# Adding the SSD skip on VectorE and GpSimd, and centring RWKV's output instead of its values

**Profile.** One profiled execution on the slowest core, in us unless ns is written; L12 is line 12 of the kernel. 1 busy time (PEld: TensorE's weight loads), 2 busy tenths in 40 slices (PEclk: granted clock), 3 DMA queues, 4 the chain that ended last, 5 costly groups with the idle time before them and its releaser, 6 DMA issues.

```text
span 1941.5 us, 29831 instructions
## 1 busy us (share of the span) xinstructions
PE 1770.4 (91%) x12438; PEld 1271.5 (65%) x12438; DVE 917.8 (47%) x1344; ACT 672.9 (35%) x950; POOL 499.5 (26%) x362
## 2 busy tenths in 40 slices
PE   5989999999769999999999589889997979969998
PEld 2889997795534444444444366668885749958887
DVE  4286623677712112121222665464456775765553
ACT  3454347442301112111111344444334443334342
POOL 1268887100133445454453100000000001400000
PEclk9999999999879999999999788889998989999999
DMA  8545551166599998979888532155444500023442
GB/s 357 183 151 181 195 178 63 66 239 255 237 426 423 419 381 326 393 297 421 354 333 350 205 110 107 55 200 189 180 181 144 194 22 25 4 87 147 180 178 102
DMA packets 64970, 414.41 MB, mean 213 GB/s; under 512 B 20612, under 2 KB 20628, under 8 KB 24528
## 3 DMA queue, kind: packets, MB, share of 16 engines
q0 software_dynamic: 37808, 218.05, 27.9%
q1 hardware_dynamic: 26624, 192.95, 26.6%
q10 hardware_dynamic: 416, 1.66, 0.2%
HBM read 550.99 MB, written 2.10 MB: 285 GB/s over the span
## 4 chain that ended last, share of the span: by engine, by line
PE 78%; DVE 9%; DMA 6%; ACT 3%; issue 3%; POOL 1%; DVEq 0%; POOLq 0%; ACTq 0%
PE ps L1063 12%; PE ps L804 10%; PE ps L805 10%; PE ps L806 10%; PE ps L1082 6%; PE ps L842 4%; PE ps L840 4%; PE ps L841 4%; PE ps L1096 3%; PE ps L858 2%; PE ps L1429 2%; PE ps L1049 1%; DMA ring<-in_moe_dn,arena 1%; DMA spare<-in_moe_gu,arena 1%; DMA arena<-in_moe_dn,arena 1%
## 5 line engine op out<-in xcount | busy, mean ns | idle before, releaser
L805 PE MATMUL ps<-ring_lo,arena_r 128*128 128x512 f32 x888 | 355.0, 400 | 0.0
L1063 PE MATMUL ps<-arena 128*32 128x512 f32 (+2 forms) x832 | 244.3, 601 | 6.9 <-DMA spare<-in_moe_gu,arena 4.2
L804 PE MATMUL ps<-arena_r 128*128 128x512 f32 x528 | 211.3, 400 | 9.7 <-DVE arena_r L2227 9.7
L842 PE MATMUL ps<-arena_r,ring_lo 128*128 128x256 f32 x768 | 217.5, 283 | 0.0
L806 PE MATMUL ps<-arena_r 128*128 128x512 f32 x528 | 207.4, 393 | 0.0
L1063 PE MATMUL ps<-ring,arena 128*32 128x512 f32 (+2 forms) x560 | 201.7, 601 | 3.0 <-DMA ring<-in_moe_gu,arena 1.0
L805 PEld LDWEIGHTS ps<-ring_lo,arena_r 128*128 128x128 f32 x888 | 171.0, 193 | 35.6
L2201 DVE TENSOR_TENSOR ring_lo<-ring,arena_r 128x2048 fp32r<-128x2048 f32 x66 | 150.7, 2291 | 77.5 <-ACT arena_r L1617 77.3
L1617 ACT ACTIVATE high<-ring 128x2048 fp32r<-128x2048 f32 x62 | 118.6, 1917 | 125.7 <-PE ps L840 64.8
L840 PE MATMUL ps<-arena_r,high 128*128 128x256 f32 x528 | 148.9, 282 | 3.0 <-DVE ring_lo L2201 1.3
L2573 DVE SCALAR_TENSOR_TENSOR arena<-ps,arena 128x256 f32<-128x256 f32 x38 | 18.4, 484 | 280.7 <-ACT arena L1741 280.7
(11 more groups left out here) (457 smaller groups left out, 3627.1 us busy)
## 6 DMA issues: line engine op xcount, KB each, us to landing
ring<-in_weights SPq DMA_DIRECT2D x183, 1024.0 KB, 4.8
arena<-in_ln POOLq DMA_DIRECT2D x2, 1024.0 KB, 7.4
arena<-in_lora POOLq DMA_DIRECT2D x1, 1152.0 KB, 5.4
arena<-in_x POOLq DMA_DIRECT2D x1, 1024.0 KB, 12.3
h_rows<-arena ACTq DMA_DIRECT2D x1, 1024.0 KB, 12.7
arena<-in_bands POOLq DMA_DIRECT2D x1, 1024.0 KB, 11.7
arena<-in_rw_kk_ka POOLq DMA_DIRECT2D x2, 512.0 KB, 7.4
arena<-in_rw_w0a POOLq DMA_DIRECT2D x1, 1024.0 KB, 4.8
```

The lines of the kernel that those rows point to most:

```text
L804: head = pe.matmul(dst, hi, w, start=start, stop=False, skip_group_check=True)
L805: pe.matmul(dst, hi, rest, start=False, stop=False, skip_group_check=True)
L842: mm = pe.matmul(dst, rest, hi[:, k, :], start=False, stop=(k == count - 1))
L1063: mm = pe.matmul(pb("moe", mu("gu", i))[at, :], x_cols[:, k, at], gu_w[s % SETS][:, k * 512:(k + 1) * 512], start=(k == 0), stop=(k == KC ...
```

**Timings so far.**

| | before |
|---|---|
| time, median of 3 runs | 1945.72 us (1943.3 to 1946.19) |
| profiled execution, its own time | 1943.3 us |
| its span in the profile | 1941.5 us |
| TensorE busy | 1770.4 us (91%) |
| VectorE busy | 917.8 us (47%) |
| ScalarE busy | 672.9 us (35%) |
| GpSimd busy | 499.5 us (26%) |
| chain that ended last | PE 78%, DVE 9%, DMA 6%, ACT 3%, issue 3%, POOL 1% |

**Reference program.**

```python
def ssd_chunked(xg, dt, A, Bg, Cg):            # 2 chunks of 128 tokens, 8 groups of 4 heads of 64
    X = (xg * dt[..., None]).reshape(b, nc, l, g, r, p)
    ...
    scores = CB[:, :, :, None] * Lmat
    y_diag = jnp.einsum("bcgrls,bcsgrp->bclgrp", scores, X)
    states = jnp.einsum("bclgn,bclgrp->bcgrpn", Bc, X * decay_states[..., None])
    ...
    y_off = jnp.einsum("bclgn,bcgrpn->bclgrp", Cc, prev) * out_decay[..., None]
    return (y_diag + y_off).reshape(b, s, g, r, p)

y = y + ssd_D.reshape(G, R)[:, :, None] * xg
y = gated_rmsnorm(y.reshape(b, s, SSD_INNER), z, ssd_norm_w)     # y * silu(z), then a norm by group

def _rwkv7_step(state, inp):                   # 16 heads of 64, 256 tokens
    r_t, w_t, k_t, v_t, a_t, b_t = inp
    sa = jnp.einsum('bhvk,bhk->bhv', state, a_t)
    state = (state * w_t[:, :, None, :] + sa[..., None] * b_t[:, :, None, :]
             + v_t[..., None] * k_t[:, :, None, :])
    return state, jnp.einsum('bhvk,bhk->bhv', state, r_t)

mean = jnp.mean(y, axis=-1, keepdims=True)
var = jnp.mean(jnp.square(y - mean), axis=-1, keepdims=True)
y = ((y - mean) * lax.rsqrt(var + GN_EPS)).reshape(b, s, d) * ln_w + ln_b
bonus = jnp.sum(rh * kh * r_k, axis=-1, keepdims=True) * vh
y = y + bonus.reshape(b, s, d)
```

**Modification.** In SSD, ScalarE's skip and TensorE's identity product are taken out, and each of the four diagonal products becomes a group of its own. In the first chunk VectorE makes D * x in `y_part` and adds it to the diagonal part out of PSUM, then multiplies by the gate in a pass of its own; before, it multiplied by the gate while it read PSUM. In the second chunk GpSimd makes D * x, and VectorE adds it to the carried part. In RWKV, v is no longer centred, GpSimd no longer adds the mean to the bonus, and VectorE subtracts the mean of each head from each tile of the output y before the squares. ScalarE's level copies of the second pair of quads change their order, and `round_tile("rw_o", 0)` comes after them.

```diff
@@ -562,8 +562,6 @@
         chunk_s = [ap.rearrange("p (h n) -> p h n", n=HD)
                    for ap in (buf(1)[:, D:D + 512], buf(1)[:, D + 512:2 * D], buf(8)[:, 0:512])]
 
-        v_mean = sml("dt", 32)
-
         def by64(c):
             return slice(CH * c, CH * c + CH)
 
@@ -681,7 +679,13 @@
                     x_dt(q + 1)
                 if q < 14:
                     decay_operand(q + 2)
-            pool.wait_ge(sem("ssd_y"), GROUPS)
+                if t == 0:
+                    continue
+                if q >= 2:
+                    pool.wait_ge(sem("ssd_y"), q - 1)
+                pool_step(pool.tensor_tensor(heads(y_part[:, q % 2, :]), heads(xs_tok[:, t, g * 256:(g + 1) * 256]),
+                                             row_heads(row1("D", HEADS), HD, g), ALU.mult), "ssd_skip")
+            pool.wait_ge(sem("ssd_y"), 16)
             full(pool, "sc_out", 7)
             all_read(pool, "ssd_out", 8)
             row(buf(7), a["ln1"]).then_inc(sem("ln_in"), 16)
@@ -773,7 +777,6 @@
             pool.wait_ge(sem("bonus"), 1)
             all_read(pool, "g2", 4)
             pool_step(pool.tensor_tensor(heads(buf(11)), heads(buf(10)), spread(sml("dec", 32), HD), ALU.mult))
-            pool_step(pool.tensor_tensor(heads(buf(11)), heads(buf(11)), spread(v_mean, HD), ALU.add))
             pool_step(pool.tensor_tensor(tok(buf(11)), tok(buf(11)), rows(buf(12)[:, D:2 * D], NT), ALU.add))
             pool_step(pool.tensor_tensor(tok(buf(11)), tok(buf(11)), g_tok, ALU.mult))
             pool_step(pool.tensor_tensor(g_tok, g_tok, rows(buf(12)[:, 0:D], NT), ALU.mult), "y_parts")
@@ -1214,11 +1217,9 @@
                 pe.wait_ge(sem("ssd_scores"), q + 1)
                 claim(pe, "ssd", 4 * q + 2)
                 for h in range(HPG):
-                    pe.matmul(pb("ssd", 4 * q + 2)[:, h * HD:(h + 1) * HD], ssd_s[:, q % 2, h, :],
-                              ssd_xdt[:, q % 2, h * HD:(h + 1) * HD], start=(h == 0), stop=False, skip_group_check=True)
-                pe.wait_ge(sem("ssd_skip"), q + 1)
-                filled(pe.matmul(pb("ssd", 4 * q + 2)[:, 0:256], ident, y_part[:, q % 2, :], start=False, stop=True,
-                                 skip_group_check=True), "ssd", 4 * q + 2)
+                    mm = pe.matmul(pb("ssd", 4 * q + 2)[:, h * HD:(h + 1) * HD], ssd_s[:, q % 2, h, :],
+                                   ssd_xdt[:, q % 2, h * HD:(h + 1) * HD], start=True, stop=True)
+                filled(mm, "ssd", 4 * q + 2)
                 if t == 0:
                     if q == 0:
                         all_read(pe, "BT", 2)
@@ -1541,7 +1542,6 @@
 
             for q in range(2):
                 products(q)
-            pe.wait_ge(sem("v_centred"), 1)
             for q in range(2):
                 value_sums(q)
             for lv in range(6):
@@ -1812,47 +1812,26 @@
             for t in range(NT):
                 full(act, "dec", t)
                 step.read(fn(sml("dec", HEADS, t * HEADS), pb("dec", t)[:, 0:HEADS], ACT.Exp), "dec", t)
-            def gated_rows(q):
-
-                if q < GROUPS:
-                    was_read(act, "ssd", 4 * q + 2)
-                else:
-                    act.wait_ge(sem("ssd_y"), q - GROUPS + 1)
-
-            def skip(q):
-
-                t, g = q // GROUPS, q % GROUPS
-                if q >= 2:
-                    full(act, "ssd", 4 * (q - 2) + 2)
-                for h in range(HPG):
-                    ins = fn(y_part[:, q % 2, h * HD:(h + 1) * HD],
-                             xs_tok[:, t, g * 256 + h * HD:g * 256 + (h + 1) * HD], ACT.Copy,
-                             scale=row1("D", HEADS)[:, g * HPG + h:g * HPG + h + 1])
-                ins.then_inc(sem("ssd_skip"), 1)
-
             def square(q):
 
-                gated_rows(q)
+                act.wait_ge(sem("ssd_y"), q + 1)
                 step(fn(square_out, y_q[:, q, :], ACT.Square, accum_out=sml("sq", 1, q)))
 
-            skip(0)
             for q in range(16):
                 full(act, "ssd", 4 * q + 1)
                 step.read(fn(ssd_e[:, q % 2, :], pb("ssd", 4 * q + 1), ACT.Exp), "ssd", 4 * q + 1)
-                if q < 15:
-                    skip(q + 1)
                 if 1 <= q <= 8:
                     full(act, "ssd", 4 * q - 1)
                     step.read(fn(ssd_state[:, q - 1, :], pb("ssd", 4 * q - 1)[:, 0:256], ACT.Copy), "ssd", 4 * q - 1)
                 if q == 11:
                     round_tile("sc_out", 2, turn=True)
                 if q == 13:
-                    was_read(act, "ssd", 4 * (GROUPS - 1) + 2)
+                    act.wait_ge(sem("ssd_y"), GROUPS)
                     fn(rbuf(5), buf(11), ACT.Copy).then_inc(sem("scv_hi"), 1)
                 if q >= 2:
                     square(q - 2)
             square(14)
-            gated_rows(15)
+            act.wait_ge(sem("ssd_y"), 16)
             step(fn(square_out, y_q[:, 15, :], ACT.Square, accum_out=sml("sq", 1, 15)), "ssd_squares")
             partial_sums("gate1a", 0)
             root(16)
@@ -2064,14 +2043,11 @@
             for q in range(2):
                 level(2 + q, 0)
                 solved(q)
-            level(2, 1)
-            level(3, 1)
-            level(2, 2)
+            for lv in (1, 2, 3):
+                for q in (2, 3):
+                    level(q, lv)
             full(act, "rk", rk("yq", 1))
             round_tile("rw_o", 0)
-            level(3, 2)
-            level(2, 3)
-            level(3, 3)
             for q in (2, 3):
                 level(q, 4)
             root(16)
@@ -2406,16 +2382,20 @@
                 hs, cols = slice(g * HPG, (g + 1) * HPG), slice(g * 256, (g + 1) * 256)
                 if q < 15:
                     scores(q + 1)
+                rest = y_part[:, q % 2, :]
                 if t == 0:
-                    full(dve, "ssd", 4 * q + 2)
-                    step.read(tt(y_q[:, q, :], pb("ssd", 4 * q + 2)[:, 0:256], zs[:, t, cols], M), "ssd", 4 * q + 2)
-                    continue
-                was_read(dve, "dec", 1)
-                full(dve, "ssd", 4 * q + 3)
-                step.read(tt(heads(carried), heads(pb("ssd", 4 * q + 3)[:, 0:256]), spread(dec2[:, 1, hs], HD), M),
-                          "ssd", 4 * q + 3)
+                    step(tt(heads(rest), heads(xs_tok[:, 0, cols]), spread(row1("D", HEADS)[:, hs], HD), M))
+                else:
+                    dve.wait_ge(sem("ssd_skip"), q - 7)
+                if t == 1:
+                    was_read(dve, "dec", 1)
+                    full(dve, "ssd", 4 * q + 3)
+                    step.read(tt(heads(carried), heads(pb("ssd", 4 * q + 3)[:, 0:256]), spread(dec2[:, 1, hs], HD), M),
+                              "ssd", 4 * q + 3)
+                    step(tt(carried, rest, carried, A))
+                    rest = carried
                 full(dve, "ssd", 4 * q + 2)
-                step.read(tt(y_q[:, q, :], pb("ssd", 4 * q + 2)[:, 0:256], carried, A), "ssd", 4 * q + 2)
+                step.read(tt(y_q[:, q, :], pb("ssd", 4 * q + 2)[:, 0:256], rest, A), "ssd", 4 * q + 2)
                 step(tt(y_q[:, q, :], y_q[:, q, :], zs[:, t, cols], M), "ssd_y")
             dve.wait_ge(sem("scv_hi"), 1)
             step(tt(rbuf(11), buf(11), rbuf(5).bitcast(F32), S), "scv_lo")
@@ -2776,16 +2756,20 @@
             step(stt(out=buf(6), in0=buf(13), scalar=-1.0, in1=buf(6), op0=M, op1=M), "rw_tilde")
             step(tt(buf(3), buf(3), buf(5), M), "rw_tilde")
             step(tt(buf(9), buf(9), buf(5), M), "rw_tilde")
-            step(dve.tensor_reduce(sml("dec", 32), heads(spare[:, 1, :]), AX_X, A))
-            all_read(dve, "rw_v", 4)
-            step(dve.tensor_reduce(v_mean, heads(buf(10)), AX_X, A))
-            step(ts(v_mean, v_mean, 1.0 / HD, None, M))
-            step(tt(heads(buf(10)), heads(buf(10)), spread(v_mean, HD), S), "v_centred")
-            step(tt(v_mean, v_mean, sml("dec", 32), M), "bonus")
+            step(dve.tensor_reduce(sml("dec", 32), heads(spare[:, 1, :]), AX_X, A), "bonus")
             eye = const("eye", CH)
 
             def tile_heads(ap, t):
                 return heads(tok(ap)[:, t, :])
+
+            def tile_mean(t):
+
+                step(dve.tensor_reduce(sml("sq", 16, 16 * t), tile_heads(b14, t), AX_X, A))
+                step(ts(sml("sq", 16, 16 * t), sml("sq", 16, 16 * t), 1.0 / HD, None, M))
+
+            def tile_centred(t):
+
+                step(tt(tile_heads(b14, t), tile_heads(b14, t), spread(sml("sq", 16, 16 * t), HD), S))
 
             def tile_squares(t):
 
@@ -2882,6 +2866,8 @@
             level(2, 3)
             carried_out(0)
             level(3, 3)
+            tile_mean(0)
+            tile_centred(0)
             level(2, 4)
             tile_squares(0)
             level(3, 4)
@@ -2895,6 +2881,8 @@
                 chunk_maps(q)
             chain(2)
             carried_out(1)
+            tile_mean(1)
+            tile_centred(1)
             tile_squares(1)
```

**Estimate beforehand.** TensorE bounds the SSD loop at 2.84 us a step, and the bound was expected to move to VectorE. Loop -1.5, tile 1 +2.7 and tile 0 +2.1 sum to +3.3 us, 1949.0 us; range 1943.5 to 1954.5 us.

**After the run.** Change in run time: +0.62%.

| | before | after |
|---|---|---|
| time, median | 1945.95 us (4 runs, 1943.3 to 1947.19) | 1958.03 us (4 runs, 1952.69 to 1961.37) |
| profiled execution, its own time | 1943.3 us | 1957.46 us |
| its span in the profile | 1941.5 us | 1955.7 us |

The ratio is 1.0062, 95% interval 1.0039 to 1.0086: slower by 0.6%, 8 to 17 us. Single executions of one kernel lie up to 17 us apart in these runs (1952.18 to 1968.79 us for the changed kernel), so sizes of stages are read from traces, and times only as ratios.

A forecast was written before the change was run, and what follows sets the result against it.

The forecast's parts named there:

- VectorE would become the loop's bound: SSD loop: removing two identity matmuls, 0.49 us a step, from TensorE gives VectorE their work and moves the bound there.
- what centring y costs: RWKV, VectorE's chain: +2.7 us for tile 1; +2.1 us for tile 0, about 0.5 us of idle time absorbing some.
- the loop's term: SSD loop: -3.5 to +0.5 us over the first chunk, -0.3 to +3.7 us over the second; taken as -1.5 us.
- a surcharge of 0.25 us on a small pass: VectorE's two-SBUF-operand operation in the SSD loop: 0.67 us beside a busy GpSimd, perhaps 0.42 us without.
- little back from v: RWKV: centring v lay behind ScalarE's copies of the transposes, so taking it off frees little; no size given.
- the first chunk's range: SSD loop: VectorE's step of 1.5 us becomes 2.3 to 2.8 us; -3.5 to +0.5 us over 8 steps.
- the second's: SSD loop, second chunk: VectorE's step of 2.6 us becomes 2.7 to 3.2 us; -0.3 to +3.7 us over 8 steps.
- The way to a slower end: SSD loop: VectorE and GpSimd block each other, two-operand SBUF passes take 0.67 us or more; loop loses 4 us, 1954.5 us.

The follow-up runs named there:

- the filler: One unread 256-wide product per SSD step, four in the last, on TensorE: with the SSD half alone 1.0005 to before, with the full change 1.0046.
- the RWKV half alone: The changed kernel with the SSD loop of before put back, ScalarE's new order kept: ratio 1.0048 (1.0029 to 1.0067) to before.
- ScalarE's old order: Level copies and rw_o tile 0's rounding ordered as before: with RWKV's change alone 1.0024 to before, with the full change and light filler 1.0012.
- the SSD half alone: The changed kernel with RWKV of before, ScalarE's order included: ratios 1.0035 (1.0019 to 1.0052) and 1.0023 (1.0009 to 1.0036) to before.

**Why the prediction was wrong.**

It forecast 1949.0 us, 0.2% above before, with 1954.5 us as the upper end; the kernel took 1958.03 us, a ratio of 1.0062 (1.0039 to 1.0086). That VectorE would become the loop's bound and what centring y costs were right or nearly so; a GpSimd pass in RWKV, the size of the loop's term and TensorE's clock were not.

Of the 14.2 us between the two profiled spans, 8.4 arose in RWKV (from the last scaling of k to the last pass of the output), where 4.8 were forecast, 2.4 in the SSD loop, where -1.5 was forecast, and 3.6 between the loop and VectorE's first pass over sc_out, where nothing was; 1.5 arose after RWKV and 1.7 came back elsewhere, no more than such stretches differ between traces. In that trace the three misses are of like size; the first is the only one whose removal shows in the times.

**The main cause, which it did not have in RWKV: a GpSimd pass that holds up a VectorE pass.** The diff also moves ScalarE's rounding of rw_o's first weight tile to a place behind its level copies, and the prediction passed over that. GpSimd subtracts that rounded tile from the weights as soon as it is ready, a pass of 5.11 us over two SBUF operands. With the new order it starts at 1690.71, just ahead of VectorE's squares of tile 0 of the output, which also read two SBUF operands: they took 4.80 us instead of 1.22 and ended 1.08 us after GpSimd. TensorE stood still for 4.29 us, and its granted clock fell to 0.50. The squares took 4.80 us in every trace with the new order (the full change with and without the filler, the RWKV half alone), and 1.22 us in both traces with the old one; putting only ScalarE's order back shortened RWKV by 4.8 and by 5.6 us (by 4.4 us, between the means of six traces, in the stretch that holds the squares), and took the ratio from 1.0046 (1.0029 to 1.0064) to 1.0012 (0.9998 to 1.0026) where the SSD loop was that of the full change with TensorE kept busy. The trace of before already had the price. Here are two GpSimd passes over two SBUF operands, and VectorE's 512-wide passes of the triangular solve beside them, whose like took 0.69 us when GpSimd was idle:

```profile
1652.43 4.53 POOL L777 TENSOR_TENSOR arena<-arena 128x2048 f32<-128x2048 f32 x1
1657.03 4.85 POOL L778 TENSOR_TENSOR arena<-arena,spare 128x2048 f32<-128x2048 f32 x1
```

```profile
1653.03 4.47 DVE L2823 TENSOR_TENSOR spare<-spare,cst 128x512 f32<-128x512 f32 x1 [1.17 <-PE ps L1429]
1657.43 5.01 DVE L2823 TENSOR_TENSOR arena<-arena,cst 128x512 f32<-128x512 f32 x1
```

Each VectorE pass there ends some 0.5 us after GpSimd's. It cost little at that place, as TensorE had other products and was busy 11.92 of the 12 us from 1652 to 1664; at the squares of tile 0 it had none. The Trainium skill, "SBUF — State Buffer", section "SBUF: two separate sides", says that a VectorE operation with two SBUF inputs and a GpSimd operation that reads SBUF take turns at a port that is locked for a whole instruction. These traces agree: 4.80 us for 1.22 us of work. The prediction knew such waits, but priced them as a surcharge of 0.25 us on a small pass; beside a long GpSimd pass the price was nearly all that was left of that pass, 3.6 us here.

**The centring of y: nearly right.** It was to cost 2.7 us ahead of tile 1's squares and 2.1 us for tile 0, 4.8 us in all, with little back from v. Tile 1's three passes took 2.7 us on the chain. With ScalarE's old order, where only the centring is left, the stretch with tile 0 (between VectorE's additions of the carried part to tile 0 and to tile 1) was 1.6 and 1.8 us longer than before. The whole of RWKV was 5.6 us longer than the 114.8 us of before in one of these traces and 4.0 us in the other, but five traces with RWKV as before spread from 114.1 to 115.9 us.

**The SSD loop: the bound moved to VectorE, as said, but at a wrong price.** The prediction took 2.4 to 2.9 us a step in the first chunk and 2.8 to 3.3 us in the second, and -1.5 us for the loop. That -1.5 us is the middle of the first chunk's range alone (-3.5 to +0.5 us); the second's (-0.3 to +3.7 us) has its middle at +1.7, so that the two middles make +0.2 us, and nothing is said for leaving the second out. Even so the forecast would have been 1950.7 us. Of the steps, the second chunk's was right (3.15 us). The first chunk's was 3.12 us: the scores took 1.10 us instead of at most 0.77 and D * x 0.73 instead of at most 0.67, and the scores start inside a GpSimd pass and end 0.56 us behind it. That looks like the same hold-up, read from the trace; no run took GpSimd's work out of the loop. The way to a slower end that the prediction named, VectorE and GpSimd holding each other up through the loop, came true in part. By these two steps the loop should have lost 4.7 us; it lost less because 16 steps of 2.84 us are only 45.4 of the 49.4 us that it took before, and 16 of the new ones are 50.2 of 51.8 us. So the removal of 7.8 us of TensorE's work gave nothing: the loop was 2.4 us longer in the first trace of the full change, 1.2 us in the second, 1.1 and 1.4 us with the SSD half alone.

**TensorE's clock: left out.** TensorE now waits 1.57 us for VectorE in the loop's last step, and its granted clock can fall behind the loop. In both traces of the full change it was 0.50 there, and the way to sc_out took 16.7 and 16.8 us instead of 13.1. With products that nobody reads put into TensorE's wait, the clock stayed at 1.00 in both traces and that way took 13.0 us, though the loop in these traces, at 53.7 and 52.4 us, was 3.1 and 1.8 us longer than the 50.6 us without them, and the times with and without these products do not part. The same SSD code with the RWKV of before waited 1.57 us too and kept the clock in two traces out of two; so the wait alone does not decide it, and the cause of that difference was not found.

**What stays open.** With the SSD half alone the kernel was 0.35% (0.19% to 0.52%) and, in a second run, 0.23% (0.09% to 0.36%) slower, more than the 1.1 to 1.4 us that its two traces show in that stage; with a light filler for TensorE it was 0.05% slower (-0.08% to 0.18%). Executions that lose the clock would fit, but no trace of the SSD half caught one. With both mended, the light filler and ScalarE's old order, the full change was 0.12% slower than before (-0.02% to 0.26%). That this is near the forecast's 0.17% is luck: the loop, forecast at -1.5 us, was 3.0 us longer in that trace.

**What to carry to other kernels.**

Look, for every VectorE pass over two SBUF operands that lies on the chain, which GpSimd pass may start just before it; a change of order on a third engine that only feeds GpSimd can put one there. Price such a meeting by what is left of the GpSimd pass, not by the mean of small ones, and ask whether the engine that waits for VectorE has other work meanwhile. And when work is taken off the engine that bounds a loop, sum the next engine's step first: if that is as long, the saving becomes idle time, which can cost the first engine its clock as well.

**What the runs showed of the hardware.**

A VectorE pass of 1.22 us became one of 4.80 us beside a single GpSimd pass of 5.11 or 5.12 us, to the same hundredth of a microsecond in four traces; that GpSimd pass itself took 4.53 to 4.54 us where it met no such VectorE pass. Passes that read one operand from PSUM were not held: while that GpSimd pass ran, a level of the solve (two operands, one in PSUM, 128x512) took its usual 0.69 us. The same code of the SSD loop left TensorE's granted clock at 1.00 in two traces and at 0.50 in two others, 3.7 to 3.8 us apart in the stretch behind it.
